# Softmax denominators summed over three dilations before one product with ones

## What was changed

Three additions instead of a product for each pair. (1) The product with ones leaves pe_pv; only the left half of the bank is filled, copied and accumulated. (2) For dilation 1 GpSimd adds the two key blocks of PT straight into the right half of acc, for all pairs; for dilations 4 and 16 VectorE adds them into PS (dve_pair_sum) and GpSimd adds PS to acc at the positions of the dilation (pool_sum). acc then holds sums per partition, of all three dilations. (3) After a slot's third head VectorE copies them to bf16 in eight pieces (dve_psb), TensorE multiplies each piece of 512 columns by ones (pe_den, 32 in all), and ScalarE takes Ln from PSUM. A PT buffer now also waits for its sum before it is written again.

```diff
@@ -265,6 +265,8 @@
                 self.pe_proj(E, *divmod(gp + LEAD, 16))
             for n in self.conv_units(gp):
                 self.pe_conv(E, 0, n, self.fill)
+            for j, s in self.den_units(gp):
+                self.pe_den(E, j, s, self.fill(E, ('den', j, s)))
             self.pe_pv(E, gp)
             if gp + 2 < 192:
                 self.pe_scores(E, gp + 2)
@@ -415,22 +417,20 @@
         b = self.take(E, ('pv', gp), 5 + gp % 2)
         pb = self.psf(b)
         pt = self.PT[gp % 3]
-        pt4 = pt.rearrange('p (b t q) -> p b t q', b=2, t=2)
         E.matmul(pb[:, 0:256], lhsT=self.v_at(hi, qb), rhs=pt[:, 128:384], start=True, stop=False)
         if not s0:
             E.matmul(pb[:, 0:128], lhsT=self.v_at(hi, qb - 1), rhs=pt[:, 0:128], start=False, stop=False)
-        E.matmul(pb[:, 128:256], lhsT=self.v_at(hi, qb + 1), rhs=pt[:, 384:512], start=False, stop=True)
-        if not s0:
-            E.wait_ge(self.sem('ps'), self.sums(gp + 1))
-            mm = E.matmul(pb[:, 256:512], lhsT=self.onesb, rhs=self.PS[gp % 3], start=True, stop=True)
-        else:
-            E.matmul(pb[:, 256:512], lhsT=self.onesb, rhs=pt4[:, :, 1, :], start=True, stop=False)
-            mm = E.matmul(pb[:, 384:512], lhsT=self.onesb, rhs=pt[:, 256:384], start=False, stop=True)
+        mm = E.matmul(pb[:, 128:256], lhsT=self.v_at(hi, qb + 1), rhs=pt[:, 384:512], start=False, stop=True)
         mm.then_inc(self.full[b], 1)
 
     def sums(self, gp):
 
-        return sum(1 for i in range(gp) if not self.pair(i)[2])
+
+        return sum(2 if self.pair(i)[2] and HEADS[i // 16][1] == 0 else 1 for i in range(gp))
+
+    def pair_sums(self, gp):
+
+        return sum(1 for i in range(gp) if HEADS[i // 16][1])
 
     def pe_conv(self, E, t, n, bank):
 
@@ -468,8 +468,27 @@
     def halves(self, b):
         return self.psf(b).rearrange('p (s t) -> p s t', s=2)
 
+    def den_units(self, gp):
+
+
+        hi, pm = divmod(gp, 16)
+        j, g = HEADS[hi]
+        if j and g == 0:
+            return [(j - 1, 0)] if pm == 0 else [(j - 1, pm // 2 + 1)] if pm % 2 and pm < 15 else []
+        if hi == 11 and pm % 2 == 0 and pm:
+            return [(3, pm // 2 - 1)]
+        return []
+
+    def pe_den(self, E, j, s, b):
+
+        E.wait_ge(self.sem('psb'), 8 * j + s + 1)
+        E.matmul(self.psf(b), lhsT=self.onesb, rhs=self.piece(self.oTs, j, s), start=True,
+                 stop=True).then_inc(self.full[b], 1)
+
     def pe_quad(self, E, q):
         self.pe_product(E, q, 0)
+        if q == 0:
+            self.pe_den(E, 3, 7, self.take(E, ('den', 3, 7), 7))
         self.pe_product(E, q, 2)
         if q:
             self.pe_product(E, q - 1, 5)
...
@@ -719,6 +734,8 @@
             self.wait_free(E, ('P2', 'q', q - 1))
         else:
             self.wait_full(E, ('pv', 191))
+            E.wait_ge(self.sem('pp'), 128)
+            E.wait_ge(self.sem('ps'), self.sums(192))
         E.activation(out=self.p1, in_=self.psf(b), func=AF.Copy).then_inc(self.free[b], 1)
         if q == 0:
             self.act_den(E, 3, 7)
@@ -837,6 +854,10 @@
         v = slice(s0 * 128, 512)
         if gp >= 3:
             self.wait_full(E, ('pv', gp - 3))
+            if HEADS[(gp - 3) // 16][1]:
+                E.wait_ge(self.sem('pp'), self.pair_sums(gp - 2))
+            else:
+                E.wait_ge(self.sem('ps'), self.sums(gp - 2))
         self.wait_free(E, ('sc', gp))
         E.activation(out=self.PT[gp % 3][:, v], in_=self.sbt[gp % 3][:, v], func=AF.Exp).then_inc(self.sem('pt'), 1)
 
@@ -849,15 +870,13 @@
 
     def act_den(self, E, j, s):
 
+        b = self.wait_full(E, ('den', j, s))
+        den = self.piece(self.acc[:, 1, :], j, s)
+        src = self.psf(b)
         if j == 3:
-            self.wait_free(E, ('pv', 176 + 2 * s))
-            self.wait_free(E, ('pv', 177 + 2 * s))
-        elif s == 0:
-            self.wait_free(E, ('pv', 48 * j + 46))
-            self.wait_free(E, ('pv', 48 * j + 47))
-        den = self.piece(self.acc[:, 1, :], j, s)
-        E.activation(out=den, in_=den, func=AF.Ln).then_inc(self.sem('ln'), 1)
-        E.wait_ge(self.sem('ln'), 8 * j + s + 1)
+            src = src.rearrange('p (n r) -> p n r', r=2)
+        E.activation(out=den, in_=src, func=AF.Ln).then_inc(self.free[b], 1)
+        self.wait_free(E, ('den', j, s))
         E.activation(out=den, in_=den, func=AF.Exp, scale=-1.0).then_inc(self.sem('rden'), 1)
 
     def piece(self, row, j, s):
...
@@ -1003,6 +1022,8 @@
                 self.dve_conv(E, 0, n)
             if hi and gp + 2 < 192:
                 self.dve_scores(E, gp + 2)
+            if gp + 1 < 192 and HEADS[(gp + 1) // 16][1]:
+                self.dve_pair_sum(E, gp + 1)
             if j and g == 0 and pm == 0:
                 self.dve_oT(E, j - 1, 0)
             if g:
@@ -1010,12 +1031,17 @@
             elif hi:
                 b = self.wait_full(E, ('pv', gp))
                 E.wait_ge(sem('oT'), 8 * (j - 1) + pm // 2 + 1)
-                E.tensor_copy(out=self.acc[:, :, pm * 256:(pm + 1) * 256],
-                              in_=self.psf(b).rearrange('p (c t) -> p c t', c=2)).then_inc(free[b], 1)
+                E.tensor_copy(out=self.acc[:, 0, pm * 256:(pm + 1) * 256], in_=self.psf(b)[:, 0:256]).then_inc(free[b], 1)
             if not hi:
                 self.dve_scores(E, gp + 2)
             if j and g == 0 and pm % 2 == 1 and pm < 15:
                 self.dve_oT(E, j - 1, pm // 2 + 1)
+            if g == 2 and pm == 15 and j < 3:
+                self.dve_psb(E, j, 0)
+            if j and g == 0 and pm % 2 == 0 and pm < 14:
+                self.dve_psb(E, j - 1, pm // 2 + 1)
+            if hi == 11 and pm % 2 == 1:
+                self.dve_psb(E, 3, pm // 2)
             for n in self.conv_units(gp):
                 self.dve_conv_taps(E, n)
         for q in range(NQ):
@@ -1314,19 +1340,42 @@
             self.wait_free(E, ('pv', gp - 2))
         r, n = divmod(qb, (S // d) // 128)
         st = r + d * 128 * n
-        av = self.acc[:, :, st:st + 255 * d + 1:d]
+        av = self.acc[:, 0, st:st + 255 * d + 1:d]
         b = self.wait_full(E, ('pv', gp))
-        E.tensor_tensor(out=av, in0=self.psf(b).rearrange('p (c t) -> p c t', c=2), in1=av,
-                        op=ALU.add).then_inc(self.free[b], 1)
-
-    def dve_oT(self, E, j, s):
+        E.tensor_tensor(out=av, in0=self.psf(b)[:, 0:256], in1=av, op=ALU.add).then_inc(self.free[b], 1)
+
+    def dve_pair_sum(self, E, gp):
+
+
+        s0 = self.pair(gp)[2]
+        pt4 = self.PT[gp % 3].rearrange('p (b t q) -> p b t q', b=2, t=2)
+        out = self.PS[gp % 3]
+        E.wait_ge(self.sem('pt'), gp + 1)
+        if gp >= 3:
+            E.wait_ge(self.sem('ps'), self.sums(gp - 2))
+        if s0:
+            E.tensor_copy(out=out[:, 0, :], in_=pt4[:, 0, 1, :])
+        E.tensor_tensor(out=out[:, s0:2, :], in0=pt4[:, s0:2, 0, :], in1=pt4[:, s0:2, 1, :],
+                        op=ALU.add).then_inc(self.sem('pp'), 1)
+
+    def dve_psb(self, E, j, s):
+
 
         if s == 0:
             if j:
                 E.wait_ge(self.sem('od'), 16 * j)
+                E.wait_ge(self.sem('oT'), 8 * j)
             else:
                 E.wait_ge(self.sem('gst0'), 32)
                 E.wait_ge(self.sem('gst1'), 32)
+        E.wait_ge(self.sem('ps'), self.sums(178 + 2 * s if j == 3 else 48 * j + 48))
+        E.tensor_copy(out=self.piece(self.oTs, j, s), in_=self.piece(self.acc[:, 1, :], j, s)).then_inc(self.sem('psb'), 1)
+
+    def dve_oT(self, E, j, s):
+
+        if s == 0:
+            self.wait_free(E, ('pv', 48 * j + 46))
+            self.wait_free(E, ('pv', 48 * j + 47))
         sl = slice(s * 512, (s + 1) * 512)
         E.wait_ge(self.sem('rden'), 8 * j + s + 1)
         E.tensor_tensor(out=self.oTs[:, sl], in0=self.acc[:, 0, sl], in1=self.acc[:, 1, sl],
@@ -1624,12 +1673,7 @@
             for n in self.conv_units(gp):
                 if n % 3 == 1:
                     self.pool_conv(E, n // 3)
-            if not self.pair(gp)[2]:
-                pt4 = self.PT[gp % 3].rearrange('p (b t q) -> p b t q', b=2, t=2)
-                E.wait_ge(sem('pt'), gp + 1)
-                if gp >= 3:
-                    self.wait_full(E, ('pv', gp - 3))
-                E.tensor_tensor(out=self.PS[gp % 3], in0=pt4[:, :, 0, :], in1=pt4[:, :, 1, :], op=ALU.add).then_inc(sem('ps'), 1)
+            self.pool_sum(E, gp)
             if hi == 11 and pm % 2 == 1 and pm > 1:
                 self.pool_oT(E, pm // 2 - 1)
             if pm == 1 and hi + 2 < 12:
@@ -1705,6 +1749,37 @@
             E.wait_ge(sem('xo_g2'), 3 * g + 3)
             E.tensor_tensor(out=xa[:, hi], in0=xa[:, hi], in1=u2, op=ALU.add).then_inc(sem('xo_add'), 1)
 
+    def pool_sum(self, E, gp):
+
+
+        sem = self.sem
+        hi, qb, s0 = self.pair(gp)
+        j, g = HEADS[hi]
+        pm = gp % 16
+        if g == 0:
+            pt4 = self.PT[gp % 3].rearrange('p (b t q) -> p b t q', b=2, t=2)
```

(33 more changed lines are left out.)

## What the kernel has to compute

```python
scores = einsum('brnqhe,brnkhe->brnhqk', qb, kw) * (E ** -0.5)
scores = where(mask, scores + bias, NEG_INF)
p = exp(scores - m)
denom = sum(p, axis=-1)
o = einsum('brnhqk,brnkhe->brnqhe', p, vw) / denom
lse = m + log(denom)
...
w_grp = softmax(stack(lses), axis=0)              # over the three groups
o_attn = einsum('gbsh,gbshe->bshe', w_grp, stack(outs))
y_attn = o_attn @ w_branch_attn
```

## The kernel as it stood

| | |
|---|---|
| time, median of 3 runs | 2319.42 us (2316.44 to 2616.81) |
| the profiled execution's own time | 2321.43 us |
| its span on the slowest core | 2319.8 us |
| TensorE busy | 2218.7 us (96%) |
| VectorE busy | 1423.5 us (61%) |
| ScalarE busy | 1052.4 us (45%) |
| GpSimd busy | 875.7 us (38%) |
| chain that ended last | TensorE 84%, DMA 7%, VectorE 3%, issue 3% |

### One profiled run, no edit

One profiled execution on the slowest core, in us unless ns is written; L12 is line 12 of the kernel. 1 busy time (PEld: TensorE's weight loads), 2 busy tenths in 40 slices (PEclk: granted clock), 3 DMA queues, 4 the chain that ended last, 5 costly groups with the idle time before them and its releaser, 6 DMA issues.

```text
span 2319.8 us, 42771 instructions; the slowest of 8 cores (2305.8 to 2319.8 us)
## 1 busy us (share of the span) xinstructions
PE 2218.7 (96%) x13388; PEld 1283.7 (55%) x13388; DVE 1423.5 (61%) x2006; ACT 1052.4 (45%) x1871; POOL 875.7 (38%) x938
## 2 busy tenths in 40 slices
PE   4999999999988999999999999989999999999998
PEld 3555455555544888876666666634444444444443
DVE  5664256776768788874444455667666576556564
ACT  2652355555653433344444444467778771111111
POOL 0011387656523677653333333310000122445443
PEclk9999999999999999999999999999999999999999
DMA  9978347487765734195444443673323786444442
GB/s 264 272 227 255 119 151 200 115 210 198 207 170 151 207 81 126 52 263 169 150 150 151 150 147 109 175 165 128 128 91 122 163 166 205 181 182 172 173 163 109
DMA packets 125635, 383.79 MB, mean 165 GB/s; under 512 B 10596, under 2 KB 69092, under 8 KB 105960
## 3 DMA queue, kind: packets, MB, share of 16 engines
q1 hardware_dynamic: 101736, 302.41, 39.8%
q0 software_dynamic: 21952, 75.51, 15.8%
q10 hardware_dynamic: 1728, 3.15, 0.4%
HBM read 284.55 MB, written 138.41 MB: 182 GB/s over the span
## 4 chain that ended last, share of the span: by engine, by line
PE 84%; DMA 7%; DVE 3%; issue 3%; ACT 1%; POOL 1%; SPq 1%; DVEq 0%; ACTq 0%; POOLq 0%
PE ps L506 18%; PE ps L617 15%; PE ps L591 13%; PE ps L378 13%; PE ps L248 6%; PE ps L519 5%; PE ps L553 4%; DMA big<-x 3%; PE ps L526 2%; DMA fd<-big 2%; DMA big<-wsd 2%; PE ps L445 1%; PE ps L404 1%; PE ps L419 1%; PE ps L566 1%
## 5 line engine op out<-in xcount | busy, mean ns | idle before, releaser
L506 PE MATMUL ps<-big 128*128 128x256 bf16 x4144 | 463.4, 273 | 7.6 <-DVE big L1108 4.6
L506 PEld LDWEIGHTS ps<-big 128*128 128x128 bf16 x4144 | 403.5, 98 | 67.8 <-issue 13.6
L591 PE MATMUL ps<-big 128*128 128x512 bf16 x1792 | 391.6, 380 | 20.2 <-ACT big L910 9.6
L617 PE MATMUL ps<-big 128*128 128x512 bf16 x1792 | 387.4, 379 | 3.8 <-ACT big L707 2.8
L378 PE MATMUL ps<-big 128*128 128x512 bf16 x1536 | 361.7, 380 | 0.0
L591 PEld LDWEIGHTS ps<-big 128*128 128x128 bf16 x1792 | 174.7, 98 | 236.0 <-issue 29.9
L617 PEld LDWEIGHTS ps<-big 128*128 128x128 bf16 x1792 | 175.1, 98 | 216.0 <-issue 5.4
L378 PEld LDWEIGHTS ps<-big 128*128 128x128 bf16 x1536 | 143.3, 98 | 144.7 <-issue 3.2
L1306 DVE TENSOR_TENSOR big<-ps,big 128x384 f32<-128x384 f32 (+1 forms) x192 | 121.3, 632 | 137.4 <-PE ps L406 137.3
L248 PE MATMUL ps<-big 128*128 128x512 bf16 x768 | 173.3, 383 | 9.5 <-DVE big L1266 4.9
L841 ACT ACTIVATE big<-big 128x384 bf16<-128x384 f32 (+1 forms) x192 | 111.9, 583 | 142.2 <-DVE big L1306 142.1
(11 more groups left out here) (179 smaller groups left out, 3347.9 us busy)
## 6 DMA issues: line engine op xcount, KB each, us to landing
big<-x SPq DMA_DIRECT2D x64, 512.0 KB, 7.4
fd<-big SPq DMA_DIRECT2D x128, 256.0 KB, 3.2
big<-fd SPq DMA_DIRECT2D x32, 1024.0 KB, 7.0
big<-hsd SPq DMA_DIRECT2D x15, 1792.0 KB, 12.1
big<-w_ada SPq DMA_DIRECT2D x24, 1024.0 KB, 7.6
wsd<-big POOLq DMA_DIRECT2D x20, 1024.0 KB, 9.2
big<-wsd SPq DMA_DIRECT2D x20, 896.0 KB, 11.1
x1s<-big SPq DMA_DIRECT2D x32, 512.0 KB, 2.7
```

Source lines behind the costliest of these rows:

```text
L506: mm = E.matmul(self.psf(b)[:, s * 256:(s + 1) * 256], lhsT=self.ws[tiles[s]][:, wi, k, :], rhs=h[:, hi, k, :], start=first and s == 0 and ...
L591: mm = E.matmul(self.psf(b), lhsT=self.w1t[q][:, wi, k, c * 128:(c + 1) * 128], rhs=h[hi][:, k, :], start=first and k == 0, stop=k == 3, s ...
L617: mm = E.matmul(self.psf(b), lhsT=rows[:, j, :], rhs=self.w2t[q][:, c, wi, :], start=first and j == 0, stop=j == 15, skip_group_check=True)
```

## Expected

The prediction took TensorE to bound the attention stage, except the last head (VectorE and a weight load). It summed 18.7 - 1 + 7.3 - 7 - 3 = 15 us faster, giving 2305 us, range 2291 to 2322.

## Timing with the edit

The kernel now needs 2.6% more time.

| | before | after |
|---|---|---|
| ratio of the times, 95% interval | 1 | 1.0257 [1.0230, 1.0283] |
| lowest time | 2316.44 us | 2374.45 us |
| profiled execution, its own time | 2321.43 us | 2374.79 us |
| its span | 2319.8 us | 2373.2 us |
| TensorE busy | 2218.7 us | 2225.2 us |

2.57% of 2319.42 us are 59.6 us; the two profiled spans differ by 53.4 us.

The account below looks back on a forecast made before the run.

Parts of the forecast that it names:

- TensorE's net gain of 18.7 us: Attention stage: 12.1 and 14.1 us of TensorE products removed, 7.5 us of 512-column products added, net 18.7 us.
- TensorE also stops waiting for GpSimd, 7.3 us: Attention stage: TensorE's waits for GpSimd's sums end, a gain of 7.3 us.
- GpSimd becomes the pace; 7 us of gain lost and 3 us of stalls: First four to five heads: GpSimd sets the pace, costing some 7 us of TensorE's gain and another 3 us of stalls.
- VectorE's saving pays for its new work, off the path: VectorE's accumulation of 1.076 us about halves, paying for new pair sums and copies; otherwise off the path.
- The last head gains nothing: Last head, paced by VectorE and a weight load: about 1 us of TensorE's net gain buys nothing there.
- the additions take 1.1 us and more, then 2330 us: First five heads: slow strided additions delay GpSimd's queue, exponentials and scores wait, some 25 us lost; no separate chance given.

## Afterwards

### Why the prediction was wrong: the right bottleneck, priced at a third, and two waits unseen

The forecast was 15 us faster, 2305 us, range 2291 to 2322; measured 1.0257 times the time before, 60 us slower, outside the range.

**Main cause.** GpSimd had two jobs on one in-order queue in the first heads, the adaLN sums, which TensorE needs at the start of the second, third and fourth head, and the denominators' additions; TensorE stood 4.1, 8.5 and 8.8 us for those sums. With the adaLN sums cut short the changed kernel fell from 1.0257 to 1.0104 times the time before, 35 us; the same cut in the kernel before brought 0.0011, 3 us. With GpSimd's strided additions cut short instead it fell to 1.0117. Short adaLN sums brought heads 2 to 4 from 151.7 us to 117.7, against 121.4 in the kernel before. The rest of the loss has two smaller causes, told below: TensorE's waits before the new denominator products (12 us) and the last head (17.6 us).

**TensorE's net gain of 18.7 us: right, and visible where nothing new waits.** The fifth head has 12 products of 256 columns less and 4 pairs of 256 and 128 (12 x 0.112 + 4 x 0.168 = 2.0 us by the forecast's prices of one product and one pair), the sixth 16 such pairs (2.7 us). They went from 37.8 to 36.0 us and from 35.6 to 33.0. Over the whole kernel it is hidden: TensorE was busy 6.5 us more than before with 18.7 us of work less. The clock shows why. TensorE in order of time, in the second head of the changed kernel:

```profile
312.70 2.04 PE L364 MATMUL ps<-big 128*128 128x512 f32 x2 [4.08 <-POOL big L1938]
...
316.67 3.59 PE L380 MATMUL ps<-big 128*128 128x512 bf16 x8
...
320.80 1.89 PE L380 MATMUL ps<-big 128*128 128x512 bf16 x8
```

After a wait of 4.08 us the eight products of a projection took 3.59 us, at the lower of the clock's two levels (1.2 GHz), and soon after 1.89 us at 2.4 GHz. The granted clock of 305 to 325 us is 0.74, against 0.91 before. TensorE's work in the second head, and in heads 2 to 4 together, first in the changed kernel, then in the one with short adaLN sums:

```profile
core 3: us, PE busy (x), PEclk, DMA share, GB/s
304.66:352.23 47.57, 43.11 (x229) 0.89 0.39 122
...
sum 151.64, PE 125.90; mean PE 41.97
```
```profile
306.51:344.94 38.43, 38.22 (x222) 1.00 0.54 169
...
sum 117.80, PE 114.00; mean PE 38.00
```

Of the 34 us between the two, 22 are standing and 12 are the same work at a lower clock. So these waits were paid a second time, and the prediction had no term for it. Not every wait was: with short adaLN sums TensorE waited 9.0 us in the seventh head, no more than 2.6 us at a time, at a clock of 1.00.

**"TensorE also stops waiting for GpSimd, 7.3 us": right, and beside the point.** Its waits for GpSimd's block sums ended, and 21.4 us of waits for GpSimd's adaLN sums took their place.

**"GpSimd becomes the pace; 7 us of gain lost and 3 us of stalls": the step that failed.** The forecast took the third head's pace from GpSimd's busy time, some 41 us, and lost 10 us in all; the runs put the term at 32 to 35 us. The mechanism and the place were named, the price of an addition (0.8 us, measured 0.827) was right, and so was the busy time: 41.5 us in the third head. But the head took 50.7 us. GpSimd worked 41.9 us without a break, 2.62 us a pair where TensorE's pair had taken 2.51, and then stood 8.9 us, since TensorE had stood for the last adaLN sum in GpSimd's queue and GpSimd's next addition needed TensorE's next scores. The two take turns instead of overlapping. The forecast counted busy time and didn't ask what else stands in that queue with a consumer of its own. In the second head the strided additions aren't even needed for this: with them cut short it still took 46.9 us. The kernel before had no room there: TensorE came for its adaLN sum when it was just ready and stood at most 0.23 us; a first head 3.5 us shorter made that a wait of 4.1 us. That the three probability buffers let GpSimd lag behind, so that the lag comes due at once at those products, fits the trace but was argued, not tried.

**"VectorE's saving pays for its new work, off the path": wrong.** The accumulation gave back 58 us, and the pair sums alone took 113 us, 0.9 us a pair where the shortest copy and addition were 0.17 and 0.21 us; VectorE became 45.9 us busier. Yet most of that was slack: with the pair sums replaced by a memset the kernel was only 8 us faster, and the intervals overlap. What cost more was order, a term that the prediction put at nothing. TensorE stood 25.7 us before the 32 denominator products, which come only when GpSimd's last addition and VectorE's copy are done. With those products taken from a constant tile 12 us came back: the fourth, seventh and tenth head gained 19.9 us together, and the third and the last lost some of it again. The prediction had priced these products by their 0.235 us alone.

**"The last head gains nothing": wrong side.** It lost 17.6 us (46.1 to 63.7). Without the seven denominator products there it took 53.1 us, and 48.6 without VectorE's copies as well. Three of the six copies in that head take 1.6 us each, where the shortest takes 0.42, and stand in VectorE's order ahead of the convolution's work that frees TensorE's banks. Whether the products hurt by their wait or by taking their turn in those banks stays open.

**The rival, "the additions take 1.1 us and more, then 2330 us": not what happened.** They took 0.827 us; the queue fell behind all the same.

Cutting the adaLN sums and freeing TensorE of its waits before the denominator products together took the kernel to 1.0054 times the time before. Of the 0.54% left, 12.5 us, most is the last head's loss of 21.1 us less the 10.7 us by which the other eleven heads are faster. Those eleven should have gained more by the prediction's sum; TensorE's 9.9 us of new waits for VectorE's accumulation in them are part of what is missing, and no run tried them there.

### What to carry to other kernels

When work moves to an engine with an in-order queue, list what else stands in that queue, who waits for it, and how much earlier than needed it is ready now: here it was not earlier at all. Busy time that just fits says nothing of how late those other results come, two engines that wait for each other can add their times up, and a long wait of TensorE can be paid again in its clock. A product that is cheap by its columns can be dear by its place: price it by what must be finished when TensorE comes to it. Test a blamed load by the same cut in the old kernel: 35 us in one and 3 us in the other is what made it the cause.

### What the runs showed of the hardware

A VectorE addition of two SBUF inputs of 2 columns stood up to 4.89 us beside a busy GpSimd (shortest 0.136 us); a memset in its place took 60 ns each time. In order of time, VectorE and GpSimd of the kernel with additions of two columns:

```profile
350.24 0.68 DVE L1332 TENSOR_TENSOR big<-ps,big 128x512 f32<-128x512 f32 x1
350.84 4.89 DVE L1357 TENSOR_TENSOR big<-big 128x2 bf16<-128x2 bf16 x1
355.65 0.60 DVE L1345 TENSOR_TENSOR big<-ps,big 128x256 f32<-128x256 f32 x1
```
```profile
350.40 0.79 POOL L1784 TENSOR_TENSOR big<-big 128x256 f32<-128x256 f32 x1
351.16 1.26 POOL L1942 TENSOR_TENSOR big<-big 128x512 f32<-128x512 f32 x1
352.40 0.69 POOL L1937 TENSOR_SCALAR big<-big 128x512 f32<-128x512 f32 x1
353.06 0.78 POOL L1784 TENSOR_TENSOR big<-big 128x256 f32<-128x256 f32 x1
353.80 1.25 POOL L1942 TENSOR_TENSOR big<-big 128x512 f32<-128x512 f32 x1
355.04 0.69 POOL L1937 TENSOR_SCALAR big<-big 128x512 f32<-128x512 f32 x1
355.88 0.79 POOL L1784 TENSOR_TENSOR big<-big 128x256 f32<-128x256 f32 x1 [0.16 <-DVE big L1357]
```

Six GpSimd instructions ran back to back while the addition stood, and it ended in the gap in which GpSimd itself waited for it. The instructions with one input in PSUM (L1332, L1345) kept their 0.68 and 0.60 us. The Trainium skill, "SBUF — State Buffer", section "Who interferes with whom", says that a VectorE instruction with two SBUF inputs contends with a GpSimd instruction that reads SBUF. Its section "Summary: rules for kernel authors" says that the second one to issue blocks until the first finishes. The trace agrees as to who contends; as to how long, the measured stand of 4.89 us outlasted the longest of those GpSimd instructions (1.26 us) nearly four times, so it wasn't over when one of them finished.
